# A second DMA queue for every other weight tile in the last stage of a decoder trunk

## What was changed

The whole tiles of the down projection with index 15, 17, ..., 41 (14 of 42) are issued by ScalarE on its own DMA queue, after its last activation, each with the same wait on `tile_used` and the same slot semaphore. SP skips them and issues all others, the tail included.

```diff
+        down_at = END["whole"] - WHOLE
+        ACT_TILES = range(down_at + SLOTS + 6, END["whole"], 2)
...
             for n, (src, dims) in enumerate(stream):
+                if n in ACT_TILES:
+                    continue
                 if n >= SLOTS:
                     sp.wait_ge(s["tile_used"], n - SLOTS + 1)
...
             act_out(len(FCH) - 1)
+
+            for n in ACT_TILES:
+                src, dims = stream[n]
+                act.wait_ge(s["tile_used"], n - SLOTS + 1)
+                act.dma_start(slot_view(n, int(np.prod(dims))), src).then_inc(slot_full[n % SLOTS], 16)
```

## The program it belongs to

```python
def layer_out(x, attn_o, pool_o, mods, w_out, norm2, w_gate, w_up, w_down):
    g1, sh2, sc2, g2 = mods
    x = x + g1 * (jnp.concatenate([attn_o, pool_o], axis=-1) @ w_out)
    h = rms_norm(x, norm2) * (1.0 + sc2) + sh2
    f = (jax.nn.silu(h @ w_gate) * (h @ w_up)) @ w_down
    return x + g2 * f
```

## Where the time went without the edit

| | before |
|---|---|
| time, median of 3 runs | 854.46 us (853.49 to 854.67) |
| profiled execution: its time | 855.81 us |
| profiled execution: span of the slowest core (1) | 854.0 us |
| TensorE matmul, busy | 647.7 us (76%) |
| ScalarE, busy | 74.4 us (9%) |
| DMA moved, mean rate | 283.63 MB, 332 GB/s |
| DMA in the chain that ended last | 78% |

### Its profile

One profiled execution on the slowest core, in us unless ns is written; L12 is line 12 of the kernel. 1 busy time (PEld: TensorE's weight loads), 2 busy tenths in 40 slices (PEclk: granted clock), 3 DMA queues, 4 the chain that ended last, 5 costly groups with the idle time before them and its releaser, 6 DMA issues.

```text
span 854.0 us, 6690 instructions; the slowest of 8 cores (848.8 to 854.0 us)
## 1 busy us (share of the span) xinstructions
PE 647.7 (76%) x2923; PEld 201.1 (24%) x2923; DVE 90.2 (11%) x179; ACT 74.4 (9%) x138; POOL 21.4 (3%) x35
## 2 busy tenths in 40 slices
PE   2899999997798887978549778777766666666666
PEld 1433333322253332423113111111111122111111
DVE  1351113100022302100011000000000000000002
ACT  1422123000011210200010000000000000000000
POOL 7100000000010000000000000000000000000000
PEclk9988888888968888688997878888899999999999
DMA  9999999999999999999999999999999999999994
GB/s 284 331 337 344 342 332 337 338 342 328 344 336 329 341 341 337 343 333 343 335 346 336 337 338 340 342 336 341 339 344 335 338 344 338 333 345 339 343 333 140
DMA packets 41401, 283.63 MB, mean 332 GB/s; under 512 B 5140, under 2 KB 6262, under 8 KB 9373
## 3 DMA queue, kind: packets, MB, share of 16 engines
q1 hardware_dynamic: 39627, 276.60, 95.7%
q0 software_dynamic: 1072, 3.27, 1.2%
q10 hardware_dynamic: 674, 3.34, 1.2%
HBM read 282.70 MB, written 0.53 MB: 332 GB/s over the span
## 4 chain that ended last, share of the span: by engine, by line
DMA 78%; PE 18%; DVE 1%; ACT 1%; issue 1%; POOL 0%; DVEq 0%; POOLq 0%
DMA ring<-in_w_mod 21%; DMA ring<-in_w_down 15%; DMA ring<-in_w_gate 14%; DMA ring<-in_w_up 12%; DMA ring<-in_w_out 6%; DMA ring<-in_w_in 5%; PE pair L806 4%; PE pair L1116 3%; PE pair L843 3%; DMA ring<-in_wv 3%; PE pair L1068 2%; DMA cachetok<-in_cache,idx 1%; PE pair L884 1%; PE pair L886 1%; PE pair L1017 1%; PE pair L1055 1%
## 5 line engine op out<-in xcount | busy, mean ns | idle before, releaser
L1116 PE MATMUL pair<-ring,h2T 128*36 128x512 f32 (+2 forms) x768 | 189.3, 627 | 71.0 <-DMA ring<-in_w_up 38.3
L806 PE MATMUL pair<-ring,cs 128*32 128x512 f32 x768 | 122.7, 740 | 33.0 <-DMA ring<-in_w_mod 25.7
L1068 PE MATMUL pair<-ring,aT 128*36 128x512 f32 (+1 forms) x336 | 81.9, 610 | 46.2 <-DMA ring<-in_w_down 45.2
L1116 PEld LDWEIGHTS pair<-ring,h2T 128*36 128x36 f32 (+1 forms) x768 | 43.5, 121 | 212.2 <-DMA ring<-in_w_up 76.1
L843 PE MATMUL pair<-wk,latT 128*128 128x512 f32 x128 | 69.8, 697 | 0.0
L806 PEld LDWEIGHTS pair<-ring,cs 128*32 128x32 f32 x768 | 20.1, 120 | 108.4 <-DMA ring<-in_w_mod 62.7
L1068 PE MATMUL pair<-ring,mixT 128*36 128x512 f32 (+1 forms) x128 | 30.7, 600 | 18.4 <-DMA ring<-in_w_out 18.4
L884 PE MATMUL pair<-ring,xT 128*51 128x512 f32 (+1 forms) x128 | 35.1, 629 | 11.4 <-DMA ring<-in_w_in 10.1
L1068 PEld LDWEIGHTS pair<-ring,aT 128*36 128x36 f32 (+1 forms) x336 | 16.9, 114 | 110.0 <-DMA ring<-in_w_down 81.4
L539 DVE TENSOR_REDUCE rk<-sqk 128x8 f32<-128x1024 f32 (+1 forms) x19 | 23.1, 1218 | 118.8 <-ACT sqk L373 97.9
L843 PEld LDWEIGHTS pair<-wk,latT 128*128 128x128 f32 x128 | 27.3, 225 | 30.3 <-issue 30.2
(11 more groups left out here) (243 smaller groups left out, 287.5 us busy)
## 6 DMA issues: line engine op xcount, KB each, us to landing
ring<-in_w_mod SPq DMA_DIRECT2D x96, 1024.0 KB, 25.6
ring<-in_w_gate SPq DMA_DIRECT2D x44, 1024.0 KB, 25.9
ring<-in_w_up SPq DMA_DIRECT2D x44, 1024.0 KB, 25.9
ring<-in_w_down SPq DMA_DIRECT2D x42, 1024.0 KB, 25.8
ring<-in_w_out SPq DMA_DIRECT2D x16, 1024.0 KB, 25.7
ring<-in_w_in SPq DMA_DIRECT2D x16, 928.0 KB, 24.1
ring<-in_w_q_b SPq DMA_DIRECT2D x3, 1024.0 KB, 26.4
xT<-in_xT ACTq DMA_DIRECT2D x2, 1040.0 KB
```

The costliest lines, as they stand in the source:

```text
L806: ins = pe.matmul(B[6 + i % 2][32 * j:32 * j + 32, :], cs[:, k, :], w[:, j * BLK:(j + 1) * BLK], start=(k == 0 and not gated), stop=(k == ...
L1068: ins = pe.matmul(pair[1][h * HALF_AT:h * HALF_AT + M, a, :], lhsT, w[:, j * BLK:(j + 1) * BLK], start=first, stop=last[a])
L1116: ins = pe.matmul(out, rows_of(h2T[:, k, :], k == 0), w[:, i, h * w_:(h + 1) * w_], start=(k == 0), stop=(k == KD - 1))
```

## A guess before measuring

The weight stream was taken to bound the stretch, with TensorE's backlog bounding the end. Adding 5.6 us for that backlog and taking off about 1.5 us for the drain, it predicted 858.5 us, range 854 to 862.5.

## Measured

Change in run time: +0.31%.

The kernel became slightly slower: 857.48 us median (855.74 to 858.52, 12 runs) against 854.94 us (853.49 to 856.86, 12 runs), ratio 1.0031 with a 95% interval of 1.0021 to 1.0040, so about 2.5 us.

What follows compares the result with a forecast made beforehand.

Steps and rivals of the forecast that it cites:

- That a second queue finds no idle DMA time to fill: Down projection, 708 to 740 us: the weight stream moves 340 GB/s at DMA share 1.00, so a second queue gains nothing there.
- That the two queues share each DMA engine evenly, so that the odd tiles run ahead: Down projection: tiles 15, 17, 19 and 21, sent on ScalarE's empty queue, land while TensorE works through 7 to 14.
- That the odd tiles stay some four pairs ahead, so that eight tiles are open when 5 MB of stream are left: End of down projection: tiles 34 to 41 and the tail still to multiply, end near 856.1 against 850.4, adding 5.6 us.
- That fewer tiles ahead even out the drain of the late DMA engines, 1.5 us less: Drain, 830 to 850 us: fewer tiles ahead may hold back early engines and help late ones, about 1.5 us off.
- The rival that was named: End drain: 3.5 MB at 340 GB/s take 10.4 us, 9.6 less, about 845 us; faster by over 0.2% had chance 0.14.

## Afterwards

### Why the prediction was right, and which sizes were off

**The cause.** The change makes the tiles arrive in pairs at the end of the down projection (the stage, counted from its first matmul), so TensorE ends with a run of two to six whole tiles without a wait where it had one before. It needed 4.54 us from the landing of the last whole tile to the end of the whole tiles' matmuls instead of 1.96 (mean of the eight cores of one execution each), the rest of the stage took as long as before, and the kernel went from 854.94 to 857.48 us. With the last eight whole tiles put back on SP's queue in order the ratio to before was 0.9999; with only the last four odd tiles on ScalarE's queue it was 1.0045; with every transfer as in the change but half of the matmuls of the last eight whole tiles left out it was 1.0002. The loss follows TensorE's open work at the end, not the number of tiles on the second queue.

**That a second queue finds no idle DMA time to fill.** Right. In the mean of eight cores the stream's last landing came 131.6 us after the stage's start before and after the change. The Trainium skill, page "DMA: Bandwidth & Descriptors", section "Issuing engines are not separate DMA queues", says that transfers of all issuing engines run on the same 16 DMA engines and interleave, and that a second issuer saves only issue time; the 131.6 us on both sides agree.

**That the two queues share each DMA engine evenly, so that the odd tiles run ahead.** Right in kind. While SP's queue was full and ScalarE's held one tile, SP's tiles landed 6 us apart instead of 3, and ScalarE's tiles landed after 10 to 13 us where SP's took 26 before the change. Of tiles 15, 17, 19 and 21, which were to land while TensorE works through 7 to 14, the first three did on the slowest core (749.1, 755.0 and 767.5 us; tile 14 landed at 771.0). The same page of the Trainium skill, section "Queues, rings and completion order", says that each DMA engine takes turns between the queues for which it has work; the doubled spacing agrees.

**That the odd tiles stay some four pairs ahead, so that eight tiles are open when 5 MB of stream are left.** This is the step that was mis-sized: it gave TensorE 5.6 us at the end (5.7 by the two ends that it names, 856.1 and 850.4), and TensorE's work behind the last whole tile grew by 2.6 us (1.96 to 4.54). The lead did not last. On the slowest core, once SP's late tile had landed, TensorE worked off ten tiles in 19 us, faster than tiles arrive, and freed slots for both queues in turn. Then both queues were about equally full and ran side by side. Two issues of ScalarE on that core in the trace of the kernel after, one early and one late in that burst of TensorE (L519 is ScalarE's issue, with its start; the last row is its time to landing):

```profile
L519 ACTq DMA_DIRECT2D ring<-in_w_down x1: 335/335/335, 774.5 to 774.5; - x1
...
DMA to landing us min/median/max: 9.8/9.8/9.8
```

```profile
L519 ACTq DMA_DIRECT2D ring<-in_w_down x1: 335/335/335, 788.4 to 788.4; - x1
...
DMA to landing us min/median/max: 21.1/21.1/21.1
```

A tile issued at 774.5 landed in 9.8 us, one issued at 788.4 took 21.1: by then three others stood ahead of it in its own queue. At the end of the same trace, the last odd tile (41, by ScalarE) and the last even one (40, by SP, L317):

```profile
L519 ACTq DMA_DIRECT2D ring<-in_w_down x1: 334/334/334, 820.3 to 820.3; - x1
...
DMA to landing us min/median/max: 19.2/19.2/19.2
```

```profile
L317 SPq DMA_DIRECT2D ring<-in_w_down x1: 328/328/328, 816.9 to 816.9; - x1
...
DMA to landing us min/median/max: 25.3/25.3/25.3
```

Tile 41 landed at 839.5 and tile 40 at 842.2: a lead of 2.7 us, not of four pairs. The run of whole tiles at the end was two tiles on this core, four on six of the others and six on one. The predicted picture was not impossible, only not this kernel's: with the last four odd tiles alone on ScalarE's queue TensorE had no burst before the last one that could have evened out the queues, the run was eight tiles on six of the eight cores and six on the other two, and TensorE needed 7.14 us behind the last whole tile, 5.2 us more than before.

**That fewer tiles ahead even out the drain of the late DMA engines, 1.5 us less.** Half of it was seen. The DMA engines were fuller in the last 10 us before the last landing (mean share 0.59 instead of 0.43, eight cores), but that brought no landing forward: the last one stayed at 131.6 us, and that of the last whole tile came 0.2 us sooner, less than the cores differ.

**What was not in the sum.** The clock: TensorE's idle time of 2 to 4 us between pairs was often followed by the lower of its two levels (1.2 of 2.4 GHz), so its busy time in the stage rose from 85.6 to 91.1 us. That costs only in the last burst. On the slowest core 1.7 us of its lag were of this kind; the five cores whose last four tiles ran in 7.06 us, at the full clock (granted 1.00), still ended 2.3 us behind the stream in the mean, against 0.66 before. With pairs ended eight tiles early, TensorE was busy 92.4 us in the stage and the kernel lost nothing.

**The sum.** Forecast 4.1 us slower (5.6 - 1.5); measured 2.5 us. Two errors of opposite sign, 3.0 us too much for TensorE (5.6 against 2.6) and a drain that gave back 0.2 instead of 1.5 us, partly cancelled: 2.6 - 0.2 = 2.4 us of stage. The direction follows from the mechanism; that the total came so near is in part luck.

**The rival that was named** (two queues even out the drain, 845 us) fell with the same number: the drain did become fuller, but the last landing did not move.

### What to carry to other kernels

Here one stream of transfers already filled the DMA engines, and splitting it over two queues changed the order of arrival and not the time of the last landing, while the consumer wants its tiles in the order of use. Early arrival of later tiles was free in the middle of the stage, where the consumer had slack to catch up, and was paid at the end, where the work that is open when the last whole tile lands is added to the time. To judge such a change, ask which landing lies on the chain and how much work stands behind it; ending the split eight tiles before the end made this one free.

### What the runs showed of the hardware that was not expected

The depth of the two queues evened out by itself: a tile on the emptier queue overtook (9.8 us to landing against 26), until a burst of the consumer refilled both, after which both took about 20 to 26 us. On the slowest core the second queue's lead at one moment said little about its lead 60 us later.

Less work on TensorE did not shorten it in proportion: with the change and half of the matmuls left out in the last eight whole tiles, the eight matmuls of a pair took 3.03 to 3.56 us on the slowest core, where eight had taken 1.91 us; the granted clock was 0.61 and 0.53 there, after waits of 2.55 and 2.70 us. In the kernel before with the same matmuls left out TensorE ended 1.12 us after the last landing instead of 0.66.

At the very end of the stream, before the change, one part in sixteen of the DMA engines' time was in use (share 0.06, 20 GB/s from 846 to 850 us). With the second queue the engines were fuller in the last 10 us of the stream: share 0.59 with the change and 0.61 with its pairs ended eight tiles early, against 0.43 before and 0.36 in the kernel before with half of the last matmuls left out. The last landing was not earlier for it; what makes it late was not tried.
